# Split weights of the first block at 64 modulo 128 bytes, its activations at 0

## The edit

All split slots get 64 bytes of room each, and a unit lies at 64 modulo 128 bytes if `still[u]` is 1, otherwise at 0. It is 1 for all units of the convolution and both feed-forwards, and of the attention for the queries and the output; the latents, keys/values and the second block's projections stay at 0. The activation buffers move behind the work area and to 0 modulo 128, in the order S, T; the input of the second block's projections (`xU`) is the same buffer shifted by 64 bytes. The constants lose one unused table, which together with the room moves what lies behind them. The last two blocks of each feed-forward loop on ScalarE and VectorE are unrolled, because the units that they split ahead no longer all have the same place.

```diff
+LINE = 16
+SPLIT_W = 2 * UNIT + LINE
...
-    ring = sb("ring", [P, RAW + 2 * SPLIT, UNIT])
-    raw = ring[:, 0:RAW, :]
-    w_split = nc.alloc_sbuf_tensor_at("w_split", [P, SPLIT, 2, UNIT], F32R, offset=RING_AT + RAW * UNIT * 4)
+    raw = sb("raw", [P, RAW, UNIT])
+    split = sb("split", [P, SPLIT * SPLIT_W])
+    split_base = nc.lookup_mloc(split).addr
+    w_split = nc.alloc_sbuf_tensor_at("w_split", [P, SPLIT * SPLIT_W], F32R, offset=split_base)
...
+    def slot_start(v, odd):
+
+        line = (split_base + 4 * v * SPLIT_W) // 64 % 2
+        return v * SPLIT_W + LINE * (line != odd)
+
+    def part(u, half, at, n):
+
+        at += slot_start(u % SPLIT, still[u]) + UNIT * half
+        return w_split[:, at:at + n]
...
-    x_slots = sb("x_slots", [P, 4, UNIT])
-    at = nc.lookup_mloc(x_slots).addr
-    xT_hi, xT_lo, xS_hi, xS_lo = (nc.alloc_sbuf_tensor_at(name, [P, KD, T], F32R, offset=at + 4 * UNIT * q)
-                                  for q, name in enumerate(("xT_hi", "xT_lo", "xS_hi", "xS_lo")))
...
     work = sb("work", [P, WORK])
+    x_slots = sb("x_slots", [P, 4 * UNIT + LINE])
+    x_at = nc.lookup_mloc(x_slots).addr
+    xS_hi, xS_lo, xT_hi, xT_lo = (nc.alloc_sbuf_tensor_at(name, [P, KD, T], F32R, offset=x_at + 4 * UNIT * q)
+                                  for q, name in enumerate(("xS_hi", "xS_lo", "xT_hi", "xT_lo")))
+    xU_hi, xU_lo = (nc.alloc_sbuf_tensor_at(name, [P, KD, T], F32R, offset=x_at + 4 * (UNIT * q + LINE)) for q, name in ((2, "xU_hi"), (3, "xU_lo")))
+    assert x_at % 128 == 0 and nc.lookup_mloc(work).addr % 128 == 0
...
-        act.activation(w_split[:, u % SPLIT, 0, 0:n], raw[:, u % RAW, 0:n], ACT.Copy).then_inc(s("hi_done"), 1)
+        act.activation(part(u, 0, 0, n), raw[:, u % RAW, 0:n], ACT.Copy).then_inc(s("hi_done"), 1)
...
+    still = [0] * U_MOE
+    for u in range(U_CONV, U_MLA):
+        still[u] = 1
+    for u in range(U_FFN2, U_WIN):
+        still[u] = 1
+    for q in (4, 5, 7, 8, 10, 11, 12, 13):
+        still[U_MLA + q] = 1
...
-        with act.Fori(0, (JF - 1) // 2) as i:
+        with act.Fori(0, FFN_LOOPS) as i:
             for q in range(2):
...
+                block(q, base + 2 + 3 * q, i * 2 + (2 + q), i)
+        for q in range(2):
+            block(q, base + 2 + 3 * q + FFN_LOOPS * RAW, 2 * FFN_LOOPS + 2 + q)
```

More of the change, by code:

```diff
@@ L48 @@
 SPLIT = 3
-RING = RAW + 2 * SPLIT
+LINE = 16
+SPLIT_W = 2 * UNIT + LINE
 SCRATCH = 2048
@@ L79 @@
 for _name, _n in (("ident", 128), ("half", 2), ("iota", 64), ("before", 128), ("ones", 128), ("causal", 384),
-                  ("keep_f", 64), ("keep_b", 64), ("fold", 64), ("ax_cos", 64), ("ax_sin", 64),
+                  ("keep_f", 64), ("keep_b", 64), ("ax_cos", 64), ("ax_sin", 64),
                   ("freq", 32)):
@@ L104, in shape_constants @@
     put("keep_b", s >= q)
-    put("fold", s == q)
     inv = np.float32(10000.0) ** (-np.arange(0, 32, 2, dtype=np.float32) / np.float32(32))
@@ L172, in program, with whole_slot, pair_part @@
     assert nc.lookup_mloc(kept_slot).addr == KEPT_AT
-    ring = sb("ring", [P, RAW + 2 * SPLIT, UNIT])
-    raw = ring[:, 0:RAW, :]
-    w_split = nc.alloc_sbuf_tensor_at("w_split", [P, SPLIT, 2, UNIT], F32R, offset=RING_AT + RAW * UNIT * 4)
[L176 to L181, removed]
+    raw = sb("raw", [P, RAW, UNIT])
+    split = sb("split", [P, SPLIT * SPLIT_W])
+    split_base = nc.lookup_mloc(split).addr
+    assert nc.lookup_mloc(raw).addr == RING_AT and split_base == RING_AT + 4 * RAW * UNIT
+    w_split = nc.alloc_sbuf_tensor_at("w_split", [P, SPLIT * SPLIT_W], F32R, offset=split_base)
+    w_raw = nc.alloc_sbuf_tensor_at("w_raw", [P, RAW, UNIT], F32R, offset=RING_AT)
+    def slot_start(v, odd):
[4 more added lines that the diff above has]
+        return w_split[:, at:at + n]
+    def whole_slot(v):
+        at = slot_start(v, 0)
+        return split[:, at:at + 2 * UNIT].rearrange("p (u n) -> p u n", u=2)
+    def pair_part(q, half):
+        if q < 2:
+            k = (U_MOE + 2 * (q + 1)) % RAW + half
+            return w_raw[:, k, :], raw[:, k, :]
+        v = (U_WOUT + q - 2) % SPLIT
+        at = slot_start(v, 0) + UNIT * half
+        return w_split[:, at:at + UNIT], split[:, at:at + UNIT]
     cst = sb("cst", [P, NCONST])
@@ L189, in program @@
     h = sb("h", [P, TT, D])
-    x_slots = sb("x_slots", [P, 4, UNIT])
-    at = nc.lookup_mloc(x_slots).addr
-    xT_hi, xT_lo, xS_hi, xS_lo = (nc.alloc_sbuf_tensor_at(name, [P, KD, T], F32R, offset=at + 4 * UNIT * q)
-                                  for q, name in enumerate(("xT_hi", "xT_lo", "xS_hi", "xS_lo")))
-    aT_hi = xS_hi[:, 0:4, :].rearrange("p (s f) t -> p s f t", s=2)
-    aT_lo = xS_lo[:, 0:4, :].rearrange("p (s f) t -> p s f t", s=2)
     small = sb("small", [P, 256])
@@ L199, in program @@
     work = sb("work", [P, WORK])
+    x_slots = sb("x_slots", [P, 4 * UNIT + LINE])
[4 more added lines that the diff above has]
+    assert x_at % 128 == 0 and nc.lookup_mloc(work).addr % 128 == 0
+    aT_hi = xS_hi[:, 0:4, :].rearrange("p (s f) t -> p s f t", s=2)
+    aT_lo = xS_lo[:, 0:4, :].rearrange("p (s f) t -> p s f t", s=2)
     ps = nc.alloc_psum_tensor("ps", [P, 8, 512], F32)
@@ L238, in load_pair @@
             sp.wait_ge(s("used"), U_WIN + 6 + q)
-        sp.dma_start(ring[:, pair_at(q) + 1, :], unit[0]).then_inc(s(f"raw_full{(U_WOUT + q) % RAW}"), 16)
+        sp.dma_start(pair_part(q, 1)[1], unit[0]).then_inc(s(f"raw_full{(U_WOUT + q) % RAW}"), 16)
     def pair_hi(act, q):
@@ L243, in pair_hi @@
         act.wait_ge(s(f"raw_full{u % RAW}"), 16 * (u // RAW + 1))
-        act.activation(w_pair[:, pair_at(q), :], ring[:, pair_at(q) + 1, :], ACT.Copy).then_inc(s("hi_done"), 1)
+        act.activation(pair_part(q, 0)[0], pair_part(q, 1)[1], ACT.Copy).then_inc(s("hi_done"), 1)
     def pair_lo(dve, q):
         dve.wait_ge(s("hi_done"), U_WOUT + q + 1)
-        dve.tensor_tensor(w_pair[:, pair_at(q) + 1, :], ring[:, pair_at(q) + 1, :], w_pair[:, pair_at(q), :].bitcast(F32), ALU.subtract)\
+        dve.tensor_tensor(pair_part(q, 1)[0], pair_part(q, 1)[1], pair_part(q, 0)[0].bitcast(F32), ALU.subtract)\
             .then_inc(s("raw_read"), 1)
@@ L256, in split_hi @@
             act.wait_ge(s("used"), num(u - SPLIT + 1, i))
-        act.activation(w_split[:, u % SPLIT, 0, 0:n], raw[:, u % RAW, 0:n], ACT.Copy).then_inc(s("hi_done"), 1)
+        act.activation(part(u, 0, 0, n), raw[:, u % RAW, 0:n], ACT.Copy).then_inc(s("hi_done"), 1)
     def split_lo(dve, u, n, i=None):
         dve.wait_ge(s("hi_done"), num(u + 1, i))
-        dve.tensor_tensor(w_split[:, u % SPLIT, 1, 0:n], raw[:, u % RAW, 0:n],
-                          w_split[:, u % SPLIT, 0, 0:n].bitcast(F32), ALU.subtract).then_inc(s("raw_read"), 1)
+        dve.tensor_tensor(part(u, 1, 0, n), raw[:, u % RAW, 0:n], part(u, 0, 0, n).bitcast(F32), ALU.subtract).then_inc(s("raw_read"), 1)
     def lo_half(dve, u, half):
         n = size[u] // 2
-        at = slice(n * half, n * half + n)
+        at = n * half
         dve.wait_ge(s("hi_done"), u + 1)
-        return dve.tensor_tensor(w_split[:, u % SPLIT, 1, at], raw[:, u % RAW, at], w_split[:, u % SPLIT, 0, at].bitcast(F32), ALU.subtract)
+        return dve.tensor_tensor(part(u, 1, at, n), raw[:, u % RAW, at:at + n], part(u, 0, at, n).bitcast(F32), ALU.subtract)
     def first_hi(act):
@@ L272, in first_hi @@
         act.wait_ge(s("first_half"), 16)
-        act.activation(w_split[:, 0, 0, 0:half], raw[:, 0, 0:half], ACT.Copy).then_inc(s("first_hi"), 1)
+        act.activation(part(0, 0, 0, half), raw[:, 0, 0:half], ACT.Copy).then_inc(s("first_hi"), 1)
         act.wait_ge(s("raw_full0"), 16)
-        act.activation(w_split[:, 0, 0, half:UNIT], raw[:, 0, half:UNIT], ACT.Copy).then_inc(s("hi_done"), 1)
+        act.activation(part(0, 0, half, half), raw[:, 0, half:UNIT], ACT.Copy).then_inc(s("hi_done"), 1)
     def first_lo(dve):
@@ L279, in first_lo @@
         dve.wait_ge(s("first_hi"), 1)
-        dve.tensor_tensor(w_split[:, 0, 1, 0:half], raw[:, 0, 0:half], w_split[:, 0, 0, 0:half].bitcast(F32), ALU.subtract)\
+        dve.tensor_tensor(part(0, 1, 0, half), raw[:, 0, 0:half], part(0, 0, 0, half).bitcast(F32), ALU.subtract)\
             .then_inc(s("first_lo"), 1)
         dve.wait_ge(s("hi_done"), 1)
-        dve.tensor_tensor(w_split[:, 0, 1, half:UNIT], raw[:, 0, half:UNIT], w_split[:, 0, 0, half:UNIT].bitcast(F32), ALU.subtract)\
+        dve.tensor_tensor(part(0, 1, half, half), raw[:, 0, half:UNIT], part(0, 0, half, half).bitcast(F32), ALU.subtract)\
             .then_inc(s("raw_read"), 1)
@@ L290, in weights @@
         if u >= U_WOUT:
[L291 to L294, removed]
+            return tuple(pair_part(u - U_WOUT, half)[0].rearrange("p (k c) -> p k c", k=k) for half in range(2))
+        return tuple(part(u, half, 0, k * c).rearrange("p (k c) -> p k c", k=k) for half in range(2))
     def passes(pe, out_ap, stat_hi, stat_lo, mov_hi, mov_lo, first, last):
@@ L343, in program @@
```

(59 more changed lines are left out.)

## What the kernel has to compute

```python
def short_conv_mixer(h, w_in, conv_w, w_out):
    gate_b, gate_c, val = jnp.split(h @ w_in, 3, axis=-1)
    z = gate_c * val
    zp = jnp.pad(z, ((0, 0), (CONV_WIDTH - 1, 0), (0, 0)))
    conv = sum(conv_w[k] * zp[:, k:k + s] for k in range(CONV_WIDTH))
    return (gate_b * conv) @ w_out

def swiglu_ffn(h, w13, w2):
    g, u = jnp.split(h @ w13, 2, axis=-1)
    return (jax.nn.silu(g) * u) @ w2

# first block, then the second
h = h + short_conv_mixer(rms_norm(h, ...)); h = h + swiglu_ffn(rms_norm(h, ...))
h = h + mla_mixer(rms_norm(h, ...), latents and keys/values of h); h = h + swiglu_ffn(rms_norm(h, ...))
h = h + concat(gla_group(...), gqa_group(...)) @ w_out
h = h + hier_moe(rms_norm(h, ...))        # 64 experts of width 512, top 2 of one group
```

## Baseline

| | |
|---|---|
| median of 3 runs | 1617.12 us (1616.87 to 1617.98) |
| span of the profiled execution | 1615.7 us |
| PE busy | 1312.8 us, 81%, 12,872 matmuls |
| DVE, ACT busy | 538.6 us (33%), 444.6 us (28%) |
| DMA | 519.44 MB, mean 321 GB/s |

### One profiled run, no edit

The page is one execution under the profiler, slowest core; times in us unless marked ns, Lnnn a source line. Parts: engine busy times, 40 slices in busy tenths (PEclk is TensorE's granted clock), DMA queues, the critical chain, the costliest instruction groups (busy, mean ns, idle before and its releaser), DMA issues.

```text
span 1615.7 us, 29952 instructions
## 1 busy us (share of the span) xinstructions
PE 1312.8 (81%) x12872; PEld 989.5 (61%) x12872; DVE 538.6 (33%) x911; ACT 444.6 (28%) x760; POOL 63.0 (4%) x84
## 2 busy tenths in 40 slices
PE   8999999999999999999676667667666766666665
PEld 8989999878999989876343343344333334333332
DVE  6665555775555568641100000001001010010001
ACT  5444343654434356621111011011011011011101
POOL 3000000002000016000000000000000000000000
PEclk9999999999999999999888898799899889898888
DMA  9555544444554535499999999999999999999997
GB/s 357 191 172 184 191 171 154 144 159 144 183 187 175 196 131 223 190 416 428 424 428 428 428 428 429 429 428 428 428 428 428 428 428 428 428 429 429 428 429 300
DMA packets 46215, 519.44 MB, mean 321 GB/s; under 512 B 5583, under 2 KB 5844, under 8 KB 8660
## 3 DMA queue, kind: packets, MB, share of 16 engines
q1 hardware_dynamic: 44928, 517.38, 78.8%
q0 software_dynamic: 896, 0.99, 0.3%
q10 hardware_dynamic: 340, 0.35, 0.1%
HBM read 517.65 MB, written 1.05 MB: 321 GB/s over the span
## 4 chain that ended last, share of the span: by engine, by line
DMA 49%; PE 46%; DVE 2%; ACT 2%; issue 1%; SPq 0%; POOL 0%; ACTq 0%; POOLq 0%; DVEq 0%
DMA work<-in_moe_units 48%; PE ps L298 12%; PE ps L300 12%; PE ps L299 12%; PE ps L2233 5%; PE ps L2224 1%; PE ps L971 1%; PE ps L970 0%; ACT w_split L257 0%; PE ps L465 0%; DVE xT_lo L545 0%; PE ps L1672 0%; DMA work<-in_conv_w 0%; PE ps L2267 0%; PE ps L1654 0%
## 5 line engine op out<-in xcount | busy, mean ns | idle before, releaser
L2224 PE MATMUL ps<-ring,work 128*32 128x256 f32 x2976 | 203.8, 420 | 98.0 <-DMA ring<-in_moe_units 97.0
L298 PE MATMUL ps<-xT_hi,w_split 128*128 128x256 f32 x960 | 269.5, 281 | 1.4 <-DVE xT_lo L545 1.4
L299 PE MATMUL ps<-xT_lo,w_split 128*128 128x256 f32 x960 | 268.1, 279 | 0.0
L300 PE MATMUL ps<-xT_hi,w_split 128*128 128x256 f32 x960 | 267.9, 279 | 0.0
L2444 DVE TENSOR_TENSOR work<-ps,work 128x128 f32<-128x128 f32 x64 | 18.7, 292 | 745.2 <-ACT work L2358 745.2
L261 DVE TENSOR_TENSOR w_split<-ring,w_split 128x2048 fp32r<-128x2048 f32 (+3 forms) x101 | 225.4, 2234 | 96.2 <-ACT w_split L257 95.0
L257 ACT ACTIVATE w_split<-ring 128x2048 fp32r<-128x2048 f32 (+3 forms) x105 | 196.0, 1869 | 152.9 <-PE ps L300 152.9
L2224 PEld LDWEIGHTS ps<-ring,work 128*32 128x32 f32 x2976 | 95.6, 118 | 195.6 <-DMA ring<-in_moe_units 120.9
L298 PEld LDWEIGHTS ps<-xT_hi,w_split 128*128 128x128 f32 x960 | 180.2, 188 | 3.4 <-issue 2.2
L299 PEld LDWEIGHTS ps<-xT_lo,w_split 128*128 128x128 f32 x960 | 179.8, 187 | 1.0
L300 PEld LDWEIGHTS ps<-xT_hi,w_split 128*128 128x128 f32 x960 | 180.3, 188 | 0.0
(11 more groups left out here) (364 smaller groups left out, 1620.8 us busy)
## 6 DMA issues: line engine op xcount, KB each, us to landing
ring<-in_moe_units SPq DMA_DIRECT2D x124, 2048.0 KB, 27.0
ring<-in_ffn_units SPq DMA_DIRECT2D x66, 1024.0 KB, 4.8
x_slots<-in_moe_units SPq DMA_DIRECT2D x32, 2048.0 KB, 25.9
work<-in_moe_units SPq DMA_DIRECT2D x32, 2048.0 KB, 27.1
ring<-in_conv_units SPq DMA_DIRECT2D x15, 1024.0 KB, 12.0
ring<-in_win_units SPq DMA_DIRECT2D x9, 1024.0 KB, 5.0
ring<-in_wo_units SPq DMA_DIRECT2D x4, 1024.0 KB, 5.8
ring<-in_wout_units SPq DMA_DIRECT2D x4, 1024.0 KB, 4.8
```

The lines of the kernel that those rows point to most:

```text
L298: pe.matmul(out_ap, stat_hi, mov_hi, start=first, stop=False, skip_group_check=True)
L299: pe.matmul(out_ap, stat_hi, mov_lo, start=False, stop=False, skip_group_check=True)
L300: return pe.matmul(out_ap, stat_lo, mov_hi, start=False, stop=last, skip_group_check=True)
L2224: last = pe.matmul(ps[CAP * j:CAP * j + CAP, b, 0:BLK], xstat[:, 4 * half + k, CAP * lane:CAP * lane + CAP], w[k][:, j // 2, BLK * (j % 2) ...
```

## Timing with the edit

Faster: a run takes 0.81% less time than it did.

| | before | changed |
|---|---|---|
| median | 1617.09 us (4 runs) | 1604.21 us (1603.84 to 1605.24, 4 runs) |
| ratio | | 0.9919, 95% interval [0.9905, 0.9933] |
| span of the profiled execution (its own time 1604.41 us after) | 1615.7 us | 1602.5 us |
| first product of the expert stage starts at | 713.76 us | 703.89 us |
| from there to the end | 901.9 us | 898.6 us |

The kernel is 12.9 us faster. The profiled spans differ by 13.2 us: 9.9 us are won before the first expert product, 3.3 us in the expert stage.

The account below looks back on a forecast made before the run. The prediction took TensorE to bound the first block and transfers the expert stage. From 1617.09 us, 11.8 us gained by channel products less 3 to 6.5 us lost gave about 7 us net: 1610 us, range 1604 to 1618.

Parts of the forecast that it names:

- TensorE sets the end in the first block: First block: L298 to L300 hold 36% of the chain of waits; time won or lost there moves the end about one for one.
- a moving operand at 64 seems to cost time: First block: products with the moving operand at 64 modulo 128 bytes take 117.8 ns, against 113.4 ns at 0.
- gain of 11.8 us for 2,688 channel products: Convolution and feed-forwards, 56 units of 48 products by channel: each product falls to 113.4 ns, saving 4.4 ns.
- loss of 3 to 6.5 us for the down units: 26 down and 4 attention output units, moving side put at 64: 720 products of 512 columns lose 4.4 to 9 ns each.
- bound by transfers, which the places leave alone: Expert stage: transfers set its time, and the changed places do not affect them; no gain or loss counted.
- the pairing is not the whole rule: First query unit, moving at 64, already ran at 113.1 ns, so part of the channel gain may not come.

## Looking back

### Why the direction was right and the size was not

The main cause: in the first block the change turned the distance between the two operands of a product, taken modulo 256 bytes. A weight unit is used in one of two ways. By channel, the weights are stationary and 256 columns of activations move; by token (the down units), the activations are stationary and 512 columns of weights move. Before, the activations lay at 192 and the split weights at 128 modulo 256. By channel the moving activations stood 64 bytes above the stationary weights (+64), and products of 256 columns ran at 117.8 ns. At 64 bytes below (-64), as in two of three split slots after the change, all but 2 of 41 units ran at 113.3 to 113.9 ns.

Two runs show that it is this and not the place modulo 128. With the activations (and the work area) alone moved by 128 bytes modulo 256 in the old kernel, where no operand changes its place modulo 128, all 56 channel units went to 113.3 to 113.9 ns, the down products from 233.3 to 228.8 ns, and the kernel took 1605.62 us. With two split slots of the changed kernel moved by 128 bytes, so that the signs are those of before and nearly every place modulo 128 is as changed, the paces were 117.8 and 233.3 ns again and the kernel took 1615.38 us.

Point by point:

- The forecast said that TensorE sets the end in the first block and that time won there moves the end one for one. Right: with the activations alone moved, the first expert product came 13.9 us sooner and the end 14.1 us. In the changed kernel 9.9 us were won up to the first expert product; the other 3.3 of 13.2 us were won behind it, in the stream of expert weights.
- It read from the trace that "a moving operand at 64 seems to cost time". Wrong as a rule, right in its effect here. The two paces it compared, 117.8 ns by channel and 113.4 ns by token, differed in which operand was at 64 on both sides at once, so they could not tell a place from a distance. That the direction came out right was therefore partly luck. With weights and activations both at 0 modulo 128 the moving side was at 0 and the channel products ran at 119.8 ns, slower than before, and the kernel took 1618.50 us.
- The gain of 11.8 us for 2,688 channel products was too large: these units won 8.6 us. Of the 56 units 43 got the fast pace and 13 (624 products) kept 117.5 to 117.8 ns. Eleven of the 13 lie in the third split slot, at 64 modulo 256, where the distance is +64 again: ten in the second feed-forward, one in the convolution. Two lie at -64 and stayed slow all the same.
- The step that failed is the loss of 3 to 6.5 us for the down units "put at 64". There is none. The 26 down units won 1.3 us. They ran at 232.9 ns in the first feed-forward and at 229.2 in the second, instead of 233.3. By the distance they gain where they moved from -64 to +64 (second feed-forward, in split slot 1) and stand nearly still where they stayed at -64 (first, in slot 2).
- The other wrong step is that the expert stage is "bound by transfers, which the places leave alone". It is bound by transfers, and just so the places count: 3.3 us. The room of 64 bytes in each split slot moved the expert loads of slots 1 and 2 from 128 to 0 modulo 256, and a 2 MB load lands there every 4.84 us instead of 4.89. With only these two put back, 257.11 MB moved between 900 and 1500 us, as before (257.09), instead of 258.20, and the kernel took 1608.09 us, of which 1.1 us arose before the expert stage. With slot 0 moved to 0 modulo 256 as well it followed to 4.84 us. The move of the work area and activation buffers from 64 to 0 modulo 128 did nothing: 4.89 us in both kernels.
- Together: the forecast had 11.8 - 4.8 (the middle of its loss) = 7 us. The profiles have 8.6 + 1.3 by channel and down units, 3.3 in the stream, 0.6 at the start, 0.1 in the attention, and 0.8 lost in the second block's projections, in all 13.2 us. The too large channel term hid part of the two wrong steps.
- The doubt that "the pairing is not the whole rule" was right. The first query unit had the distance +64 before and ran at 113.1 ns all the same. With the activations alone moved it had -64 and ran at 117.8 ns, the reverse of the other units.

On the stream the Trainium skill, "DMA: Bandwidth & Descriptors", section "How a descriptor splits into AXI transactions", says that descriptors are cut at 256-byte boundaries and that one which does not start on such a boundary has its first transaction begin at the boundary below, with unused bytes that still cost beats. The trace agrees in part: the packets here are of 16,384 bytes, and loads whose destination rows start 128 bytes past a boundary take 1.0% longer. By that page's arithmetic, an estimate, it would be 516 beats instead of 512, 0.8%. The same arithmetic, an estimate too, gives 514 beats for a start at 64 and 518 at 192, and this grading does not show: all three landed every 4.89 us. The page states this for what is read, and here it is the place written that changed, so the runs show the longer time but not that this is its reason.

What stays open: the distance does not fix the pace in every unit. In the changed kernel four of 15 channel units at +64 (three in the convolution, one at the start of the first feed-forward) ran at 113.3 ns, and two of 41 at -64 at 117.5 and 117.8. With the expert loads of slots 1 and 2 put back, and nothing in the first block moved, three units of the first feed-forward that had run at 113.3 ns ran at 117.8. With the moving units back at 0, some convolution units at -64 ran at 117.8 ns. So the same places can give either pace; that a pace is handed on from the unit before is a guess that no run tested. The four runs with the activations alone moved lie 5 us apart in two pairs, and a choice between the two paces in about a thousand products would be enough for that, which is an estimate (5 us / 4.5 ns) and not shown. Nor do the runs say what in the chip makes 64 bytes above differ from 64 below. The second block's projections lost 0.8 us on the way from their start to the first expert product. Their units by token in split slots 1 and 2, whose even place went to 0 modulo 256, moved from 113.3 to 117.8 ns. The distance there became +64, which fits. Two units by channel in the same slots went from +64 to -64 and stayed at 117.8, which does not.

### What to carry to other kernels

When a stage is bound by TensorE with a new stationary operand for every product, read the pace from the distance between starts, and compare it across units before you look for waits: here 4.5 ns per product of 256 columns was worth 8.6 us, and a gap of 128 bytes in front of the activation buffers of the old kernel, with an unused table taken out, brought the first expert product 13.9 us forward. Work out the places of both operands from the allocation, modulo 256 and not only 128, and change one alone to learn which relation counts. Look at every unit and not at one block, as some units ran at the other pace with their places unchanged. When room is added or buffers are reordered, ask what else lies behind them: in a saturated stream, a load into a slot that came to start at a multiple of 256 bytes landed 1% sooner, and two such slots of six took 3.3 us off 901.9.

### What the runs showed of the hardware

- TensorE's pace, with a new stationary operand for each product, depended on where the two operands lie to each other in SBUF, at a granted clock of 1.00. For 256 columns (moving start minus stationary start, modulo 256 bytes): 113.3 ns at -64, 117.8 ns at +64, and 118.4 to 120 ns at 0 and 128. For 512 columns: 228.8 at +64, 233.3 at -64, 226.6 to 228.6 at 0 (three units), and about 232.4 at 128. Good and bad are turned round between the two widths, so a kernel in which the same two buffers swap roles gets the good one in both.
- The rule holds for most units, not all. Of the channel units of the convolution and the feed-forwards it held for 56 of 56 in the kernel before, with the activations alone moved, and with the signs turned, and for 50 of 56 in the changed kernel. Either pace of 113.3 and 117.8 ns can occur at one distance, mostly for a whole unit, and it changed in three units from one kernel to the other with all their places the same.
- A load of 2 MB to SBUF with destination rows at 0 modulo 256 bytes took 4.84 us of a saturated queue, and 4.89 us at 64, 128 and 192 modulo 256 alike.
